# Prompt attention and sample attention issued as one stream of units, with the w_out tiles called from inside it

### What does this kernel compute?

```python
oa = ctx_self_attn(qa, ka, va, None); ob = ctx_self_attn(qb, kb, vb, sink_b)         # prompt
xp = xp + gt1 * rmsnorm(merge_heads(oa, ob, g_grp_a, g_grp_b, w_out), g_mix_post)
oa = neighborhood_attn(qa, ka, va, cache_a_k, cache_a_v, rpb_a)                       # sample: bias rpb + mask
ob = window_attn(qb, kb, vb, cache_b_k, cache_b_v, sink_b)                            # sample: window mask
xs = xs + gt1 * rmsnorm(merge_heads(oa, ob, g_grp_a, g_grp_b, w_out), g_mix_post)
```

### What does the change do?

- The units of both prompt sequences and of the sample go into one list, `all_dus`, and `attention` is called once; each unit carries its own finish function and a list of hooks that are called behind its PV.
- The two w_out tiles of prompt sequence 0 become a hook of unit 12 (sequence 1, fifth pair); those of sequence 1 a hook of unit 21 (sample, first pair, sixth key tile).
- OTn, the normalized attention output, gets a second buffer: sequence 1 has its own.
- NAM, the neighbourhood mask, is held as bf16 instead of f32, and its load goes to GpSimd's queue (which converts) instead of SyncE's.
- `norm_steps` and `force_eng` are added but called nowhere; they are left out here.

```diff
@@ -628,7 +642,8 @@
     SB = [[S.alloc("SB%d_%d" % (i, j), [128, NO], F32) for j in range(2)] for i in range(2)]
     k_SB = [[b.tk() for b in row] for row in SB]
     OT = S.alloc("OT", [128, 8, NO], F32); k_OT = OT.tks_n(8)
-    OTn = S.alloc("OTn", [128, 8, NO], BF16); k_OTn = OTn.tks_n(8)
+    OTn_b = [S.alloc("OTn%d" % i, [128, 8, NO], BF16) for i in range(2)]
+    k_OTn_b = [b.tks_n(8) for b in OTn_b]
     sq = S.alloc("sq", [128, 4, NO], BF16); k_sq = sq.tks_n(4)
     Rb = [S.alloc("Rb%d" % i, [128, NO], F32) for i in range(2)]
     k_Rb = [b.tk() for b in Rb]
@@ -639,11 +654,11 @@
     k_yjunk = [b.tk() for b in yjunk]
     HB = S.alloc("HB", [128, 7, 8, NO], BF16); k_HB = HB.tks_n(7)
     SWM = S.alloc("SWM", [128, 7, NO], BF16); k_SWM = SWM.tk()
-    NAM = S.alloc("NAM", [128, 7, NO], F32); k_NAM = NAM.tk()
+    NAM = S.alloc("NAM", [128, 7, NO], BF16); k_NAM = NAM.tk()
     hbst = [S.alloc("hbst%d" % i, [128, 8, NO], F32) for i in range(2)]
     k_hbst = [b.tk() for b in hbst]
     S.dma('pool', SWM[:], di["swmask"].ap().rearrange("k p n -> p k n"), writes=[k_SWM])
-    S.dma('sp', NAM[:], di["namask"].ap().rearrange("k p n -> p k n"), writes=[k_NAM])
+    S.dma('pool', NAM[:], di["namask"].ap().rearrange("k p n -> p k n"), writes=[k_NAM])
     rs = di["rpbsrc"]
     def hb_step(kt):
         b = kt % 2
@@ -668,7 +683,7 @@
         sl = acnt['s'] % 2; acnt['s'] += 1
         return sl
 
-    def attention(dus, finish_pair):
+    def attention(dus):
         LAG = 2
         pend = []
         pair_od = {}
@@ -704,7 +719,9 @@
                      reads=[k_PT[pt][0], k_PT[pt][1]] + u['pv_reads'],
                      writes=([kps[4 + od], kps[6 + od]] if first else []), pwrites=([] if first else [kps[4 + od], kps[6 + od]]))
                 if u['last']:
-                    finish_pair(pi, od)
+                    u['fin'](od)
+                for hk in u['hooks']:
+                    hk()
 
     def finish_pair_common(i, od, N, is_b):
         rb = acnt['rb'] % 2; acnt['rb'] += 1
@@ -719,7 +736,8 @@
         S.op('dve', lambda e: e.tensor_tensor(out=sq[:, i % 4, 0:N], in0=OT[:, i, 0:N], in1=OT[:, i, 0:N], op=ALU.mult),
              reads=[k_OT[i]], writes=[k_sq[i % 4]])
 
-    def group_norm(grp, N):
+    def group_norm(grp, N, ob):
+        OTn = OTn_b[ob]; k_OTn = k_OTn_b[ob]
         sb = 2 * s_slot()
 
         def mm(e):
@@ -752,7 +770,9 @@
                                                      op0=ALU.mult, op1=ALU.mult), reads=[ksm, k_Gbc], writes=[k_ytmp[yi]])
         S.op('pool', lambda e: e.tensor_tensor(out=x_ap, in0=x_ap, in1=ytmp[yi][0:p, :], op=ALU.add), reads=[k_ytmp[yi]], writes=[k_x])
 
-    def wout_tile(x_ap, k_x, p, cols, r):
+    def wout_tile(x_ap, k_x, p, cols, r, ob):
+        OTn = OTn_b[ob]; k_OTn = k_OTn_b[ob]
+
         def mm_fn(e, pst, hf):
             for c in range(8):
                 ins = e.matmul(pst[0:p, :], lhsT=OTn[:, c, cols], rhs=wo[:, c, hf * 512:(hf + 1) * 512], start=(c == 0), stop=(c == 7))
@@ -767,8 +787,8 @@
         kvh = hb // 4
         return 4 + kvh, 8 + kvh, None
 
+    all_dus = []
     for s in range(2):
-        dus = []
         for i in range(8):
             src = [head_src(i, 0), head_src(i, 1)]
 
@@ -793,23 +813,23 @@
                         ins = e.matmul(pD[lo:lo + 64, 0:256], lhsT=ones64[:], rhs=ptb[:, kt * 256:(kt + 1) * 256],
                                        start=(kt == 0), stop=(kt == 1), tile_position=(0, lo))
                 return ins
-            dus.append(dict(qk=qk, qk_reads=[k_KTP[src[0][0]], k_KTP[src[1][0]], k_QTP[i]], pv=pv,
-                            pv_reads=[k_VP[2 * s], k_VP[2 * s + 1], k_ones64], n=512, bias=(None, None), pair=i, first=True, last=True))
-
-        def fin(pi, od, s=s):
-            finish_pair_common(pi, od, 256, pi >= 4)
-            if pi % 4 == 3:
-                group_norm(pi // 4, 256)
-            if s == 0 and pi < 7:
-                hb_step(pi)
-        attention(dus, fin)
+
+            def fin(od, i=i, s=s):
+                finish_pair_common(i, od, 256, i >= 4)
+                if i % 4 == 3:
+                    group_norm(i // 4, 256, s)
+                if s == 0 and i < 7:
+                    hb_step(i)
+            all_dus.append(dict(qk=qk, qk_reads=[k_KTP[src[0][0]], k_KTP[src[1][0]], k_QTP[i]], pv=pv,
+                                pv_reads=[k_VP[2 * s], k_VP[2 * s + 1], k_ones64], n=512, bias=(None, None), pair=(s, i),
+                                first=True, last=True, fin=fin, hooks=[]))
+
+    def wout_prompt(s):
         for t2 in range(2):
             tt = 2 * s + t2
-            wout_tile(xP[:, tt, :], k_xP[tt], 128, slice(t2 * 128, (t2 + 1) * 128), 0)
-    if cut(4):
-        return nc, S
-
-    dus = []
+            wout_tile(xP[:, tt, :], k_xP[tt], 128, slice(t2 * 128, (t2 + 1) * 128), 0, s)
+    all_dus[8 + 4]['hooks'].append(lambda: wout_prompt(0))
+
     for i in range(8):
         src = [head_src(i, 0), head_src(i, 1)]
         for kt in range(9):
@@ -846,17 +866,18 @@
                 e.matmul(pO[64:128, 0:NO], lhsT=vs[1], rhs=pt1[:, 0:NO], start=(kt == 0), stop=(kt == 8), tile_position=(0, 64))
                 e.matmul(pD[0:64, 0:NO], lhsT=ones64[:], rhs=pt0[:, 0:NO], start=(kt == 0), stop=(kt == 8), tile_position=(0, 0))
                 return e.matmul(pD[64:128, 0:NO], lhsT=ones64[:], rhs=pt1[:, 0:NO], start=(kt == 0), stop=(kt == 8), tile_position=(0, 64))
-            dus.append(dict(qk=qk, qk_reads=kk + [k_QTO[i]], pv=pv, pv_reads=[kv_, k_ones64], n=NO, bias=bias, pair=i,
-                            first=(kt == 0), last=(kt == 8)))
-
-    def fin_s(pi, od):
-        finish_pair_common(pi, od, NO, pi >= 4)
-        if pi % 4 == 3:
-            group_norm(pi // 4, NO)
-    attention(dus, fin_s)
+
+            def fin_s(od, i=i):
+                finish_pair_common(i, od, NO, i >= 4)
+                if i % 4 == 3:
+                    group_norm(i // 4, NO, 0)
+            all_dus.append(dict(qk=qk, qk_reads=kk + [k_QTO[i]], pv=pv, pv_reads=[kv_, k_ones64], n=NO, bias=bias, pair=(2, i),
+                                first=(kt == 0), last=(kt == 8), fin=fin_s, hooks=[]))
+    all_dus[16 + 5]['hooks'].append(lambda: wout_prompt(1))
+    attention(all_dus)
     for tt, p in OTOK:
-        wout_tile(xO[0:p, tt, :], k_xO[tt], p, ocols(tt), 1)
-    S.free(QT_P, KT_P, V_P, QT_O, KT_W, V_W, KT_C, V_C, HB, SWM, NAM, OT, OTn, sq, rg, wo, *hbst, *Rb)
+        wout_tile(xO[0:p, tt, :], k_xO[tt], p, ocols(tt), 1, 0)
+    S.free(QT_P, KT_P, V_P, QT_O, KT_W, V_W, KT_C, V_C, HB, SWM, NAM, OT, sq, rg, wo, *hbst, *Rb, *OTn_b)
     for row in PT:
         S.free(*row)
     for row in SB:
```

More of the change, by code:

```diff
@@ L383, in norm_A, with norm_B @@
         return (i, pb)
-    def norm_B(tile, st):
+    def norm_B(tile, st, force_eng=None):
         (x_ap, k_x, p, hT, k_hT, colsel, ab, r, pre) = tile
@@ L388, in norm_B @@
         eng = 'act' if i % 2 == 1 else 'dve'
+        if force_eng is not None:
+            eng = force_eng
         for kc in range(8):
@@ L399, in norm_B, with norm_steps, th @@
                      reads=[kps[pb], k_ABT[ab]], pwrites=[k_hT])
+    def norm_steps(tiles, force_eng=None):
+        state = {}
+        thunks = []
+        for k in range(len(tiles) + 1):
+            def th(k=k):
+                if k < len(tiles):
+                    state[k] = norm_A(tiles[k])
+                if k >= 1:
+                    norm_B(tiles[k - 1], state[k - 1], force_eng)
+            thunks.append(th)
+        return thunks
     def norm_pipeline(tiles, extras=()):
```

### What does the profiler show before the change?

The page is one execution under the profiler, slowest core; times in us unless marked ns, Lnnn a source line. Parts: engine busy times, 40 slices in busy tenths (PEclk is TensorE's granted clock), DMA queues, the critical chain, the costliest instruction groups (busy, mean ns, idle before and its releaser), DMA issues.

```text
span 700.4 us, 9469 instructions; the slowest of 8 cores (687.1 to 700.4 us)
## 1 busy us (share of the span) xinstructions
PE 470.1 (67%) x2623; PEld 226.6 (32%) x2652; DVE 292.5 (42%) x547; ACT 308.3 (44%) x739; POOL 166.9 (24%) x156
## 2 busy tenths in 40 slices
PE   0256558999989437451977764382798777739993
PEld 0013223454456212220332222241354444414441
DVE  0005455122333264614026537544266767672221
ACT  0304771111100544511775645764377777772121
POOL 2001113200013023346100004413144453411222
PEclk9997665699999757565895558577699999988997
DMA  8999997962301986780000000999978788700111
GB/s 148 268 160 153 199 172 96 189 95 64 88 0 20 202 119 96 98 122 1 1 1 1 1 1 0 115 164 156 107 72 80 74 79 78 73 0 1 61 61 60
DMA packets 122452, 60.93 MB, mean 87 GB/s; under 512 B 93592, under 2 KB 114842, under 8 KB 122396
## 3 DMA queue, kind: packets, MB, share of 16 engines
q0 software_dynamic: 70528, 37.95, 44.4%
q1 hardware_dynamic: 51872, 22.36, 13.8%
HBM read 92.48 MB, written 5.77 MB: 140 GB/s over the span
## 4 chain that ended last, share of the span: by engine, by line
PE 40%; ACT 13%; DVE 11%; SPq 11%; issue 10%; DMA 8%; another core or an unknown queue 3%; POOL 3%; ACTq 1%; DVEq 0%; POOLq 0%
SPq L188 11%; PE ps L506 9%; PE ps L962 8%; PE ps L516 4%; DMA wm<-w_mod 4%; PE ps L944 4%; ACT ta L917 3%; PE ps L323 3%; DVE ta L922 3%; ACT tb L920 3%; PE ps L837 2%; PE ps L845 2%; PE ps L448 2%; POOL ta L924 2%
## 5 line engine op out<-in xcount | busy, mean ns | idle before, releaser
L944 PE MATMUL ps<-h2P,wu 128*128 128x512 bf16 x341 | 82.6, 398 | 42.0 <-ACT tb L920 20.7
L917 ACT ACTIVATE ta<-ps,cbT,cwT 128x512 f32<-128x512 f32 (+1 forms) x88 | 58.5, 665 | 22.3 <-PE ps L944 22.3
L323 PE MATMUL ps<-wm,sT 128*2 128x512 bf16 x96 | 41.2, 609 | 39.9 <-ACT small L360 20.4
L922 DVE SCALAR_TENSOR_TENSOR ta<-ps,cwT,ta 128x510 f32<-128x510 f32 (+1 forms) x88 | 52.2, 612 | 36.1 <-ACT tb L920 35.2
L944 PEld LDWEIGHTS ps<-h2P,wu 128*128 128x128 bf16 x352 | 34.7, 101 | 84.6 <-issue 51.2
L924 POOL TENSOR_TENSOR ta<-ta,tb 128x257 f32<-128x257 f32 x44 | 31.1, 724 | 124.0 <-DVE ta L922 123.9
L920 ACT ACTIVATE tb<-ps,cwT 128x510 f32<-128x510 f32 (+1 forms) x88 | 50.9, 578 | 0.0
L693 ACT ACTIVATE PT<-ps 128x258 bf16<-128x258 f32 (+1 forms) x120 | 44.6, 440 | 7.5 <-PE ps L841 7.2
L962 PE MATMUL ps<-wd,aP 128*128 128x512 bf16 x172 | 39.4, 390 | 11.8 <-DVE ta L922 11.7
L747 DVE COPY ytmp<-ps 128x512 f32<-128x512 f32 (+1 forms) x26 | 17.5, 688 | 68.2 <-ACT yjunk L745 48.8
L745 ACT ACTIVATE yjunk<-ps 128x512 bf16<-128x512 f32 (+1 forms) x26 | 15.4, 592 | 67.8 <-PE ps L962 40.9
(11 more groups left out here) (157 smaller groups left out, 901.9 us busy)
## 6 DMA issues: line engine op xcount, KB each, us to landing
wm<-w_mod POOLq DMA_DIRECT2D x12, 1024.0 KB, 16.5
wu<-w_up POOLq DMA_DIRECT2D x44, 256.0 KB, 5.7
hbst<-rpbsrc SPq DMA_DIRECT2D x56, 128.0 KB, 4.8
wd<-w_down POOLq DMA_DIRECT2D x1, 5632.0 KB, 49.1
wg<-w_in POOLq DMA_DIRECT2D x4, 1024.0 KB, 15.2
xWs<-xw SPq DMA_DIRECT2D x7, 512.0 KB, 9.1
xP<-xp SPq DMA_DIRECT2D x4, 512.0 KB, 13.4
wo<-w_out POOLq DMA_DIRECT2D x1, 2048.0 KB, 18.8
```

The lines of the kernel that those rows point to most:

```text
L323: ins = e.matmul(ps[pb][0:2, :], lhsT=sT[:, kc, :], rhs=wmb[b][:, kc, :], start=(kc == 0), stop=(kc == 7))
L917: S.op('act', lambda e, a_=a_, pb=pb, ch=ch: e.activation(out=a_[:, 0:N], in_=ps[pb][:, 0:N], func=AF.Identity, bias=cbT[:, ch:ch + 1], sc ...
L922: S.op('dve', lambda e, a_lo=a_lo, u_hi=u_hi, ch=ch: e.scalar_tensor_tensor(out=a_lo, in0=u_hi, scalar=cwT[:, ch, 2:3], in1=a_lo, op0=ALU. ...
L944: ins = e.matmul(ps[pb][:, 0:N], lhsT=wu[b][:, kc, gv, :], rhs=hT[:, kc, 0:N], start=(kc == 0), stop=(kc == 7))
```

### What were the times without the change?

| what | us |
|---|---|
| time before, median of 2 (702.34 to 705.76) | 704.05 |
| the profiled execution's own time | 701.72 |
| its span on the slowest core (8 cores: 687.1 to 700.4) | 700.4 |
| busy: TensorE 67% of the span | 470.1 |
| busy: VectorE 42% | 292.5 |
| busy: ScalarE 44% | 308.3 |
| busy: GpSimd 24% | 166.9 |

### Did it help?

Run time stayed within half a per cent, down by 0.45%.

The changed kernel takes 699.11 us (median of 39 runs), the kernel before beside it 702.06 us (38 runs); the ratio is 0.9955, with a 95% interval of 0.9939 to 0.9972. (The ratio compares executions in the faster of two states of the chip; the medians are of all.) It is faster by about 3 us, well inside 2%. The profiled execution took 704.57 us with a span of 702.8 us on its slowest core (683.4 to 702.8): a single execution spreads by more than the change is worth, and its slowest core is longer than before although the mean of the eight spans fell from 695.6 to 693.0 us. So the stage has to be read by intervals within it.

The account below looks back on a forecast made before the run. The prediction took the loads of the bias tables HB to bound the kernel where the change acts. Stall removed less w_out and its norm, 16 - 9.5 - 3 = 3.5 us saved, gave 700.5 us, with 694 to 706 as the range.

Parts of the forecast that it names:

- The tables set the end: At the HB additions: the bias tables' loads bound the kernel there, so the last addition's end at 320.8 us stays.
- The stall: Behind the last HB addition: w_out copies waited 19.39 us for ytmp; without that, the eighth sample unit comes 16 us earlier.
- The price: Right behind the sample's eighth unit: two w_out tiles cost 9.48 us of TensorE, plus about 3 us for ScalarE's norm.
- The net: Over the attention stage: 16 - 9.5 - 3 = 3.5 us saved, with everything behind it shifting as a whole.
- The mask's move: On GpSimd's queue behind the window mask: the mask lands near the first HB addition's start, 256.40 us, without effect.
- The slower ending named beforehand: At the HB chain: mask 10 us late delays it equally, w_out at half clock takes 4 us more; about 714 us.

### Why was the prediction right?

The main cause: the change ends a stall of 16 us between the last bias table (HB) and the sample's attention, and gives 13 us of it back, 11 of them because the two w_out tiles of prompt sequence 1, which used to run while TensorE waited for the tables, now run behind them. What is left is 3 us of 700. From the start of the last HB addition to the first load of w_up took 120.8 us before and 117.8 after (means of eight cores); the time went from 702.06 to 699.11 us, a ratio of 0.9955 (0.9939 to 0.9972).

- **The tables set the end, and the change leaves them alone.** The prediction had the last HB addition stay where it was. From the first prompt QK to it took 80.4 us before and 82.4 after; with the one stream and the old mask 80.1, with the new mask and the two tiles called right behind the last prompt unit 80.4. In the kernels tried this interval spreads to 85.7 us without following the change. Right, as far as a spread of some us lets one say. What the earlier call of sequence 0's two tiles does by itself no run shows; it acts within this interval.
- **The stall.** The prediction read it from one wait: VectorE idle for 19.39 us, as the copies of w_out needed the buffers ytmp, which come free only through GpSimd's residual additions, which stand behind seven HB additions in GpSimd's queue. It expected the sample's eighth unit 16 us earlier. Its QK came 21.9 us behind the start of the last HB addition before and 5.5 after, 16.3 us less. That the queue was the cause was shown from two sides. With just these residual additions moved to VectorE in the old kernel, three separate attention calls and nothing else changed, the wait for ytmp was gone and the kernel ran at 0.9909 (0.9875 to 0.9942) of the time before, where the change itself gets 0.9955; that QK came 13.1 us behind the addition and not 5.5, as w_out of sequence 1 started late on most cores. And with the two tiles of the changed kernel called right behind the last prompt unit, TensorE waited 15.47 us for the copies into ytmp again, and that QK was back at 19.0 us.
- **The price.** The prediction put the tiles at 9.5 us of TensorE and 3 us until ScalarE is through their norm, 12.5 in all. The stretch from that eighth unit to the last sample QK grew by 13.0 us (69.6 to 82.6). With the two tiles left out of the changed kernel it was 71.4 us, and the ratio to the kernel before 0.9803 (0.9748 to 0.9859). So the tiles cost 11.1 us: on the slowest core 8.56 of w_out and then waits of 1.27 us for VectorE's copies and 1.43 us for ScalarE. The other 1.9 us are not the tiles'. The prediction had nothing for them, as it let the rest of the sample run at its old pace; that 12.5 came so near 13.0 is in part luck. TensorE spent less of that stretch at its upper clock level without the tiles than before the change (24.7 us for 28.6, means of eight cores), which goes the same way; no run sets the clock apart.
- **The net.** 16 - 12.5 = 3.5 us was predicted; 3.0 was measured in the stage and about 3 in the time. The 700.5 us were counted from 704.05, the median of two executions; from the 702.06 us of the 38 the same saving gives 698.6, where 699.11 was measured. Of the 3.0, 0.24 us is a term that the prediction left out: an HB addition takes 3.95 us with the mask in bf16, 4.19 with f32, and with the old mask in the one stream the eighth unit came 5.8 us behind the start of the last addition, not 5.5.
- **The mask's move.** No effect was predicted. With the move alone the old kernel ran at 0.9993 (0.9966 to 1.0019), which leaves room for 1.3 us of cost at most, and with the move undone the changed kernel ran at 0.9956 (0.9932 to 0.9979), as the full change does. The slower ending named beforehand, a mask that lands 10 us late, didn't come: the mask was issued at 236.5 us and took 16.0 us to land, and the first addition started at 259.08, waiting for its own loads. The Trainium skill ("DMA: Bandwidth & Descriptors", Rules for kernel authors) says that issuing from another engine saves issue time and adds no bandwidth; the ratio of 0.9993 agrees.

What came out after the result and was wrong at first: I read the 2 us by which the tables came later in the profiled execution as the mask's cost. The times don't bear that out, and the interval is as long in a kernel with the mask where it was (85.7 us). And the place of the deferred tiles, which the change moves with care, matters little: with the tiles called right behind the last prompt unit, so that they run in the wait and meet the full buffers again, the ratio was 0.9969 (0.9943 to 0.9995). Its interval holds that of the full change in large part: a head start of two units without the tiles' price is worth about as much as one of seven with it.

### What carries over to other kernels?

When an engine waits for a buffer, follow the buffer to the queue that frees it: here small additions stood in program order behind long ones that waited for loads, and moving them to another engine gained about twice what reordering the consumers did (0.9909 against 0.9955). When work is deferred to get out of a stall, look at what the engine did in that time: work taken out of a wait and put behind it costs its full length again. A profiled execution that is longer than the one before proves nothing about a change of half a per cent; intervals from one event of the stage to another, over all cores, say more, if they are held against the measured ratio: here one of them spread by 5 us from execution to execution.

### What did the runs show of the hardware?

GpSimd's additions hold up VectorE, and it goes by operand. While GpSimd adds HB (4.18 us from 299.14, with the residual additions on VectorE), a VectorE multiplication that takes one operand from PSUM takes its usual 0.43 us, and the next, with both operands in SBUF, takes 3.93 instead of 0.43 and ends 0.3 us behind the addition. In the seven kernels profiled, all 108 of these second multiplications that start inside an HB addition, more than 0.6 us ahead of its end, end 0.28 to 0.29 us behind it; the 71 that take an operand from PSUM take 0.42 to 0.43 us there. The Trainium skill ("GPSIMD Engine Reference", Key points) says that GpSimd shares its SBUF interfaces with VectorE and that instructions with two SBUF inputs contend; these rows agree, and show that the short instruction is held to the end of the long one.

TensorE's granted clock was 0.50 in the stretch from 304 to 325.8 us after the change (the lower level, 1.2 GHz), in which it waited 8 us between single units, and a QK took 0.37 to 0.39 us. It rose to 1.00 at 330.5, within w_out, and behind w_out a QK took 0.27 to 0.28. A head start of units in a wait is run at the low clock, and that costs nothing in the wait. The units right behind it are at the low clock too: the eighth ran at 0.50 on all eight cores after the change, on three of them before.
